# The modulation of the next token group, issued before the output projection of the current one

## The chip, the cores and the metric

The kernel runs as one program on all 8 cores of a Trainium2 chip. Each core computes a share of its own; the cores exchange nothing. The metric is the time of the slowest core on the device, in microseconds (us).

## The reference, cut to what matters

Four layers, alternately a convolution layer (layers 0 and 2) and an attention layer (1 and 3), are applied to two kinds of tokens with the same weights.

```python
for i in range(4):
    shift, scale, gate = split(silu(cond) @ ada_w[i] + ada_b[i], 3)
    h = x * rsqrt(mean(x * x) + eps) * norm_g[i] * (1 + scale) + shift     # "modulation"
    if i % 2 == 0:                                                         # conv layer
        a, b, z = split(h @ conv_w_in, 3)
        u = depthwise_conv31(a * sigmoid(b)) + dw_b
        out = (silu(layer_norm(u)) * silu(z)) @ conv_w_out                 # output projection
    else:                                                                  # attention layer
        q, k, v, z = split(h @ na_w_in, 4)
        out = (attention(q, k, v) * silu(z)) @ na_w_out                    # output projection
    x = x + gate * out
y = x * rsqrt(mean(x * x) + eps) * final_g                                 # final norm
```

Sample tokens (a latent grid of 64 columns) attend to a neighbourhood of 8 x 16 and 512 cached context keys; prompt tokens attend to the 256 tokens of their own sequence. The two kinds never read each other, so within a layer their order is free.

## The kernel before

Each core holds two groups of tokens, features on the partitions (8 chunks of 128) and tokens along the free axis: the sample group S with 1664 tokens (26 grid rows, of which some are computed on two cores) in tiles of 512, 512, 512 and 128, and the prompt group P with 512 tokens in two tiles of 256. Both residuals stay in SBUF in f32 (XS, XP). The loop at L727 goes over the layers, and in each layer over S and then P; every such stage ends with `S.barrier()`, at which every engine waits for all engines and for all DMAs issued so far.

A stage begins with `modulate` (L331). For each tile, `rms_rstd` (L315) has ScalarE square the 8 chunks into the 8 slots of SQ (L318) and TensorE add them up over the partitions with a matrix of ones (L322, 8 matmuls into one PSUM bank); ScalarE takes the root (L326), VectorE the reciprocal (L328). Then VectorE multiplies each chunk by the scale and the reciprocal into one of 6 temporaries (L337), and ScalarE adds the shift and writes the bf16 input HT of the stage (L340). HT is one buffer for both groups.

A conv stage (L373) then computes two projections per feature chunk (L392) and their gated product (L398), lets POOL build the diagonal matrices DG of the 31 taps (L400), and runs the convolution on TensorE (L411). LayerNorm sums follow (L427 squares into SQ, L432 means, L435 sums of squares), then the z projection (L348) with its SiLU and product on ScalarE and VectorE (L455 to L465). An attention stage (L471) runs eight pairs of heads, each with its projections (L348, L555), scores, softmax, transposition (L642), copies (L650, L653) and value product (L668). Both end with `out_proj` (L356): 8 output chunks times the tiles, 8 matmuls each (L365) into one of four PSUM banks, and an evacuation on VectorE that adds the gated result to the residual (L368).

Nothing plans the order: each engine gets its instructions in the order of the program text, and a wait on a semaphore ahead of an instruction holds back all that follows on that engine. The helper `S.op` works out these waits from the names read and written. Weights come through three buffers; `wnext` (L237) issues on POOL's queue the load that is two blocks ahead, as soon as the block before the current one has been read, so POOL's own work (U memsets, DG) and the loads share one queue. The blocks of `ada_w`, from which the shifts, scales and gates of later layers come, are taken one by one behind the convolutions of layer 0 (`ada_step`), and the last two at the start of layer 1.

After the last layer the final norm runs for S and then for P: `rms_rstd`, a product on VectorE into a temporary (L747), and an output DMA from there.

Of the kernel before, what the change touches and what calls it, by code (L numbers as in the profile page):

```python
# [7 lines left out]
BF16 = mybir.dt.bfloat16  # L8
ALU = mybir.AluOpType
AF = mybir.ActivationFunctionType  # L10
# [5 lines left out]
NCH = 8  # L16
# [3 lines left out]
TP = 512  # L20
# [125 lines left out]
def build_program(depth=DEPTH, sched=None):  # L146
# [34 lines left out]
    with ExitStack() as st:  # L181
# [12 lines left out]
        SQ = sb("SQ", [128, NCH, 512], BF16)  # L194
        NT = 6
# [119 lines left out]
        def rms_rstd(g, t0, nt, xr):  # L315
            Xg = X[g.gi]
            for c in range(NCH):
                S.op("act", lambda e, c=c: e.activation(out=SQ[:, c, :nt], in_=Xg[:, c, t0:t0 + nt], func=AF.Square),  # L318
                     R=[xr(c)], W=[("SQ", c)])
            ps, pk = statps()  # L320
            for c in range(NCH):
                S.op("pe", lambda e, c=c: e.matmul(ps[:, :nt], lhsT=ONES[:], rhs=SQ[:, c, :nt],  # L322
                                                    start=(c == 0), stop=(c == NCH - 1)),
                     R=["ONES", ("SQ", c)], W=[pk])
            t1, k1 = tmpr()
            S.op("act", lambda e: e.activation(out=t1[:, :nt], in_=ps[:, :nt], func=AF.Sqrt, bias=EPSB[:, 0:1], scale=1.0),  # L326
                 R=[pk, "EPSB"], W=[k1])
            S.op("dve", lambda e: e.reciprocal(out=t1[:, :nt], in_=t1[:, :nt]), R=[k1], W=[k1])  # L328
            return t1, k1

        def modulate(g, i):  # L331
            Xg = X[g.gi]
            for ti, (t0, nt) in enumerate(g.tiles):
                t1, k1 = rms_rstd(g, t0, nt, lambda c: ("X", g.gi, c))
                for c in range(NCH):
                    t2, k2 = tmp()
# [3 lines left out]
                    S.op("act", lambda e, c=c, t2=t2: e.activation(  # L340
                        out=HT[:, c, t0:t0 + nt], in_=t2[:, :nt], func=AF.Identity,
                        bias=MODS[:, i, g.v, c:c + 1], scale=1.0), R=[k2, ("MODS", i)], W=[("HT", c, ti)])

        def proj_mm(wb, wk, col0, g, ti):
            t0, nt = g.tiles[ti]
            ps, pk = projps()
            for c in range(NCH):
                S.op("pe", lambda e, c=c: e.matmul(ps[:, :nt], lhsT=wb[:, c, col0:col0 + 128], rhs=HT[:, c, t0:t0 + nt],  # L348
                                                    start=(c == 0), stop=(c == NCH - 1)),
                     R=[wk, ("HT", c, ti)], W=[pk])  # L350
            return ps, pk, t0, nt, ti
# [21 lines left out]
        def conv_layer(i, g, lst):  # L373
# [8 lines left out]
            modulate(g, i)  # L382

            def glu(n):
                wb, wk = wnext([(0, 256, "cab", j * 8 + n, 0)])
                ub = n % 2
                for ti, (t0, nt) in enumerate(g.tiles):
                    pa, ka = projps()
                    pb, kb = projps()
                    for (ps, pk, col0) in ((pa, ka, 0), (pb, kb, 128)):  # L390
                        for c in range(NCH):
                            S.op("pe", lambda e, c=c, ps=ps, col0=col0: e.matmul(  # L392
                                ps[:, :nt], lhsT=wb[:, c, col0:col0 + 128], rhs=HT[:, c, t0:t0 + nt],
                                start=(c == 0), stop=(c == NCH - 1)), R=[wk, ("HT", c, ti)], W=[pk])
# [30 lines left out]
            for ti, (t0, nt) in enumerate(g.tiles):  # L425
                for c in range(NCH):
                    S.op("act", lambda e, c=c: e.activation(out=SQ[:, c, :nt], in_=GT[:, c, t0:t0 + nt], func=AF.Square),  # L427
                         R=[("GT", c, ti)], W=[("SQ", c)])
# [5 lines left out]
                for c in range(NCH):  # L434
                    S.op("pe", lambda e, c=c: e.matmul(pq[:, :nt], lhsT=ONES[:], rhs=SQ[:, c, :nt],  # L435
                                                        start=(c == 0), stop=(c == NCH - 1)), R=["ONES", ("SQ", c)], W=[kq])
# [31 lines left out]

            out_proj(g, i, "cwout", j)

        def na_layer(i, g, lst):  # L471
# [27 lines left out]
            modulate(g, i)  # L499
# [4 lines left out]
            def pair_body(n, filler):  # L504
# [39 lines left out]
                for (VV, off, vname) in ((V0, 0, "V0"),):  # L544
# [5 lines left out]
                    for q0 in range(0, len(blocks), 4):  # L550
                        quad = blocks[q0:q0 + 4]
                        ps, pk = projps()
                        for qi, (b, t0, m) in enumerate(quad):
                            for c in range(NCH):
                                S.op("pe", lambda e, c=c, qi=qi, t0=t0, m=m: e.matmul(  # L555
                                    ps[:m, qi * 128:(qi + 1) * 128], lhsT=HT[:, c, t0:t0 + m], rhs=wb[:, c, 256:384],
                                    start=(c == 0), stop=(c == NCH - 1)),
                                    R=[wk] + [("HT", c, x) for x in g.tis(t0, m)], W=[pk])
# [164 lines left out]

            out_proj(g, i, "nwout", j)

        groups = [g_ for g_ in [GS, GP] if g_.name in DBG.get('groups', 'SP')]
        for i in range(depth):  # L727
            for g in groups:
                ada_flush(i)
                if i % 2 == 1:  # L730
                    while len(ada_q) % 6:
                        ada_step()
                with ExitStack() as lst:
                    if i % 2 == 0:
                        conv_layer(i, g, lst)
                    else:
                        na_layer(i, g, lst)
                    S.barrier()

        for g in groups:  # L740
            Xg = X[g.gi]
            y_d = ysT_d if g.gi == 0 else ypT_d
            for ti, (t0, nt) in enumerate(g.tiles):
                t1, k1 = rms_rstd(g, t0, nt, lambda c: ("X", g.gi, c))
                for c in range(NCH):
# [4 lines left out]
                    S.dma("sp", tsem[k2[1]], y_d[c * 128:(c + 1) * 128, t0:t0 + nt], t2[:, :nt], R=[k2])  # L750
        S.barrier()
# [97 lines left out]
```

How the kernel before makes its waits and increments, by code:

```python
    def _wait(self, e, semkey, val):  # L43
        kid = semkey if isinstance(semkey, str) else semkey[2]
        if e == "pe" and semkey == "pe":
            return
        if self.waited[e].get(kid, 0) >= val:
            return
        self.waited[e][kid] = val
        sem = self.sem[semkey] if isinstance(semkey, str) else semkey[1]
        self.eng[e].wait_ge(sem, val)
# [25 lines left out]
    def op(self, e, fn, R=(), W=()):  # L77
        self._deps(e, R, W)
        ins = fn(self.eng[e])
        self.cnt[e] += 1
        ins.then_inc(self.sem[e], 1)
        self._commit((e, self.cnt[e]), R, W)
        return ins
# [8 lines left out]
    def dma(self, q, semkey, out, in_, R=(), W=()):  # L92
        self._deps(q, R, W)
        ins = self.eng[q].dma_start(out=out, in_=in_)
        self.dma_cnt[semkey[2]] += 16
        ins.then_inc(semkey[1], 16)
        self._commit((semkey, self.dma_cnt[semkey[2]]), R, W)
        return ins
```

## Time and profile before

| | |
|---|---|
| median of 3 runs (lowest, highest) | 3513.5 us (3512.47, 3516.8) |
| the profiled execution: its time, its span | 3515.87 us, 3514.3 us |
| spans of the 8 cores in it | 3506.1 to 3514.3 us |
| mean granted TensorE clock of the profiled core | 0.910 |
| busy: TensorE matmul, VectorE, ScalarE, POOL | 76%, 45%, 41%, 25% of the span |
| DMA, mean over the span | 42 GB/s |

The profile is one execution, taken on the slowest core. Times in its rows are us from the start of the span. PE is TensorE's matmuls, PEld its weight loads, DVE is VectorE, ACT ScalarE, POOL GpSimd, SP the queue of the output DMAs. A row of the timeline gives the start, the time that it covers, the engine, the line, the operation with output and input, how often it was merged (x8), and in brackets the idle time just before it and what ended it. PEclk is the granted TensorE clock, 1.00 for 2.4 GHz and 0.50 for 1.2 GHz.

### The profile page before, as it was taken

The numbers are of one execution on the slowest core, as the hardware profiler recorded it, in microseconds if no ns is written. First come the engines' busy times: TensorE is split into PE (matmuls) and PEld (weight loads), VectorE is DVE, ScalarE is ACT, GpSimd is POOL, SyncE is SP. The second block draws the span as 40 slices with busy tenths as digits, with TensorE's granted clock in tenths as the row PEclk, the third lists the DMA queues.
The fourth block names the chain that finished last, engine by engine and source line by source line (L and its number), as shares of the span: only waits on it lengthen the run. The fifth ranks groups of instructions, "written<-read, shape, count | busy, mean of one in ns | idle before, by whom it ended". The sixth has DMA issues, their size and how long they took to land.

```text
span 3514.3 us, 84351 instructions; the slowest of 8 cores (3506.1 to 3514.3 us)
## 1 busy us (share of the span) xinstructions
PE 2657.3 (76%) x26000; PEld 1540.0 (44%) x26000; DVE 1584.3 (45%) x2413; ACT 1452.0 (41%) x2913; POOL 872.2 (25%) x1293
## 2 busy tenths in 40 slices
PE   1699868947777877876659996795687787888664
PEld 0244424724444444444424442383344444444442
DVE  0300264156666666653340006505666666665336
ACT  0411342246555555534441115224655555553443
POOL 1121102512233322213412210160133333321240
PEclk9999998969999999997779999897899999999786
DMA  9133312950111111123311110144011111111342
GB/s 193 27 43 49 49 19 39 137 84 7 24 25 24 25 24 24 19 38 61 73 19 25 19 25 13 19 68 60 6 24 25 25 24 25 24 19 26 64 80 105
DMA packets 156072, 147.36 MB, mean 42 GB/s; under 512 B 14192, under 2 KB 148464, under 8 KB 155632
## 3 DMA queue, kind: packets, MB, share of 16 engines
q0 software_dynamic: 129680, 108.83, 21.6%
q1 hardware_dynamic: 25952, 33.14, 3.2%
q8 instruction: 218, 3.57, 0.4%
q14 instruction: 222, 1.82, 0.2%
HBM read 226.91 MB, written 17.30 MB: 69 GB/s over the span
## 4 chain that ended last, share of the span: by engine, by line
PE 64%; ACT 10%; DVE 9%; issue 7%; POOL 4%; DMA 4%; SPq 1%; ACTq 0%; POOLq 0%; DVEq 0%
PE PS L411 13%; PE PS L348 11%; PE PS L642 8%; PE PS L365 6%; PE PS L392 6%; PE PS L668 5%; PE PS L598 4%; PE PS L555 4%; POOL DD L635 3%; ACT P L627 3%; PE PS L322 2%; ACT HT L340 2%; PE PS L604 2%; DVE TR L328 2%; ACT T L462 2%
## 5 line engine op out<-in xcount | busy, mean ns | idle before, releaser
L623 DVE TENSOR_REDUCE ST<-PS 128x1 f32<-128x1024 f32 (+1 forms) x544 | 560.4, 1035 | 251.3 <-PE PS L609 107.3
L627 ACT ACTIVATE P<-PS,ST 128x1024 bf16<-128x1024 f32 (+1 forms) x544 | 523.0, 962 | 285.1 <-DVE ST L623 160.1
L348 PE MATMUL PS<-HT,WB 128*128 128x512 bf16 (+2 forms) x3072 | 568.4, 345 | 77.2 <-ACT T L455 71.2
L633 POOL TENSOR_TENSOR ST<-ST,NEG 128x1 f32<-128x1 f32 x544 | 298.3, 548 | 1023.1 <-ACT P L627 1020.4
L642 PE MATMUL PS<-DD,P 128*128 128x128 bf16 x3584 | 309.6, 227 | 284.1 <-POOL DD L635 221.3
L411 PE MATMUL PS<-U,DG 128*128 128x512 bf16 (+2 forms) x2976 | 463.3, 317 | 13.5 <-DVE U L398 13.5
L348 PEld LDWEIGHTS PS<-HT,WB 128*128 128x128 bf16 x3072 | 295.9, 106 | 324.9 <-issue 147.0
L642 PEld LDWEIGHTS PS<-DD,P 128*128 128x128 bf16 x3584 | 218.0, 100 | 487.3 <-issue 481.1
L650 ACT ACTIVATE PT<-PS 128x512 bf16<-128x512 f32 (+1 forms) x544 | 296.6, 545 | 196.6 <-PE PS L642 183.1
L411 PEld LDWEIGHTS PS<-U,DG 128*128 128x128 bf16 x2976 | 268.5, 97 | 205.6 <-issue 15.6
L653 DVE CAST PT<-PS 128x512 bf16<-128x512 f32 x416 | 285.3, 686 | 65.8 <-PE PS L668 39.8
L635 POOL TENSOR_TENSOR DD<-IDB,ST 128x128 bf16<-128x128 bf16 x544 | 216.8, 399 | 289.3 <-PE PS L609 92.3
L398 DVE TENSOR_TENSOR U<-PS,T 128x512 bf16<-128x512 f32 (+1 forms) x96 | 51.7, 538 | 524.1 <-PE PS L392 490.7
L365 PE MATMUL PS<-GT,WB 128*128 128x512 bf16 (+2 forms) x1536 | 254.2, 329 | 25.7 <-DVE GT L465 19.0
L598 PE MATMUL PS<-KT,QT 64*64 64x512 bf16 (+1 forms) x1088 | 214.9, 396 | 66.1 <-ACT P L627 65.2
L392 PE MATMUL PS<-HT,WB 128*128 128x512 bf16 (+2 forms) x1536 | 253.1, 325 | 6.7 <-DVE U L398 2.3
L400 POOL TENSOR_TENSOR DG<-IDB,DWW 128x3968 bf16<-128x3968 bf16 x32 | 218.4, 6824 | 145.8 <-PE PS L392 145.4
L322 PE MATMUL PS<-SQ,ONES 128*128 128x512 bf16 (+2 forms) x240 | 91.3, 436 | 210.9 <-ACT SQ L318 207.8
L414 ACT ACTIVATE GT<-PS,PVEC 128x512 bf16<-128x512 f32 (+1 forms) x96 | 54.0, 563 | 422.0 <-PE PS L411 385.6
L668 PE MATMUL PS<-PT,V 128*64 128x64 bf16 x3840 | 170.1, 207 | 53.0 <-ACT PT L650 52.8
L365 PEld LDWEIGHTS PS<-GT,WB 128*128 128x128 bf16 x1536 | 144.6, 101 | 134.7 <-issue 38.9
L392 PEld LDWEIGHTS PS<-HT,WB 128*128 128x128 bf16 x1536 | 142.5, 100 | 112.9 <-issue 15.7
(77 smaller groups left out, 2746.4 us busy)
## 6 DMA issues: line engine op xcount, KB each, us to landing
WB<-nwp POOLq DMA_DIRECT2D x32, 1024.0 KB, 10.0
WB<-ada_w POOLq DMA_DIRECT2D x24, 1024.0 KB, 10.4
WB<-cab POOLq DMA_DIRECT2D x32, 512.0 KB, 6.2
WB<-cz POOLq DMA_DIRECT2D x8, 1024.0 KB, 9.4
WB<-conv_w_out POOLq DMA_DIRECT2D x8, 1024.0 KB, 9.1
WB<-na_w_out POOLq DMA_DIRECT2D x8, 1024.0 KB, 8.8
XS<-xsT SPq DMA_DIRECT2D x1, 6656.0 KB, 25.4
ysT<-T SPq DMA_DIRECT2D x24, 256.0 KB, 2.3
```

The costliest lines, as they stand in the source:

```text
L348: S.op("pe", lambda e, c=c: e.matmul(ps[:, :nt], lhsT=wb[:, c, col0:col0 + 128], rhs=HT[:, c, t0:t0 + nt], start=(c == 0), stop=(c == NCH ...
L365: S.op("pe", lambda e, n=n: e.matmul(ps[:, :nt], lhsT=wb[:, n, jm * 128:(jm + 1) * 128], rhs=GT[:, n, t0:t0 + nt], start=(n == 0), stop=(n ...
L392: S.op("pe", lambda e, c=c, ps=ps, col0=col0: e.matmul(ps[:, :nt], lhsT=wb[:, c, col0:col0 + 128], rhs=HT[:, c, t0:t0 + nt], start=(c == 0 ...
L411: S.op("pe", lambda e, k=k: e.matmul(ps[:, :nt], lhsT=DG[ub][:, k, :], rhs=U[ub][:, uo + k - 15:uo + k - 15 + nt], start=(k == 0), stop=(k ...
L598: S.op("pe", lambda e, lo=lo, hi=hi, tp=tp: e.matmul(sp_[lo:hi, 0:nkl], lhsT=QT[lo:hi, q0:q0 + 64], rhs=KT[lo:hi, k0:k0 + nkl], start=True ...
L623: S.op("dve", lambda e: e.reduce_max(out=stt[:, 0:1], in_=sp_[:, 0:nk], axis=AX.X, negate=True), R=rsk, W=[stk])
L627: S.op("act", lambda e: e.activation(out=P_[:, 0:nk], in_=sp_[:, 0:nk], func=AF.Exp, bias=stt[:, 0:1], scale=1.0, accum_out=stt[:, 2:3]), ...
L633: S.op("pool", lambda e: e.tensor_tensor(out=stt[:, 3:4], in0=stt[:, 2:3], in1=NEG1[:], op=ALU.pow), R=[smk, "NEG1"], W=[("RS", ui % 2)])
L635: S.op("pool", lambda e: e.tensor_tensor(out=DD[ui % 2][:], in0=IDB[:], in1=stt[:, 3:4].to_broadcast([128, 128]), op=ALU.mult), R=["IDB", ...
L642: S.op("pe", lambda e, jj=jj: e.matmul(PS[2][:, jj * 128:(jj + 1) * 128], lhsT=P_[:, jj * 128:(jj + 1) * 128], rhs=DD[ui % 2][:], start=Tr ...
L650: S.op("act", lambda e: e.activation(out=PT_[:, 0:h0], in_=PS[2][:, 0:h0], func=AF.Copy), R=[("PS", 2, 0)], W=[(ptk, 0)])
L668: S.op("pe", lambda e, vv=vv, b=b, jj=jj, lo=lo, hi=hi, ci=ci: e.matmul(ap_[lo:hi, slot * 64:(slot + 1) * 64], lhsT=vv[:, b, lo:hi], rhs=P ...
```

## The change

The stage no longer modulates its own input. `modulate` of the *next* stage is called by a hook just ahead of the current stage's `out_proj`: P's modulation of layer i in S's stage of layer i, S's modulation of layer i+1 in P's stage of layer i, and S's final norm in P's last stage. The two groups get HT buffers of their own. To make room for the second one, the 8 slots of squares become a ring of 2, with square and matmul issued in turn, and the temporaries go from 6 to 5.

```diff
-        SQ = sb("SQ", [128, NCH, 512], BF16)
-        NT = 6
+        SQR = [sb("SQ%d" % k, [128, 512], BF16) for k in range(2)]
+        HTP = sb("HTP", [128, NCH, TP], BF16)
+        HTG = {0: HT, 1: HTP}
+        NT = 5
...
         def rms_rstd(g, t0, nt, xr):
-            for c in range(NCH):
-                S.op("act", ... activation(out=SQ[:, c, :nt], in_=Xg[:, c, t0:t0 + nt], func=AF.Square), W=[("SQ", c)])
             ps, pk = statps()
             for c in range(NCH):
-                S.op("pe", ... matmul(ps[:, :nt], lhsT=ONES[:], rhs=SQ[:, c, :nt], ...), R=["ONES", ("SQ", c)], W=[pk])
+                sq = SQR[c % 2]
+                S.op("act", ... activation(out=sq[:, :nt], in_=Xg[:, c, t0:t0 + nt], func=AF.Square), W=[("SQ", c % 2)])
+                S.op("pe", ... matmul(ps[:, :nt], lhsT=ONES[:], rhs=sq[:, :nt], ...), R=["ONES", ("SQ", c % 2)], W=[pk])
...
         def modulate(g, i):                       # and every reader of HT likewise
-                        out=HT[:, c, t0:t0 + nt], ...  W=[("HT", c, ti)])
+                        out=HTG[g.gi][:, c, t0:t0 + nt], ...  W=[("HT", g.gi, c, ti)])
...
             for ti, (t0, nt) in enumerate(g.tiles):          # LayerNorm sums of a conv layer
-                for c in range(NCH):
-                    S.op("act", ... activation(out=SQ[:, c, :nt], in_=GT[...], func=AF.Square), W=[("SQ", c)])
                 pm, km = statps()
                 pq, kq = statps()
                 for c in range(NCH):
                     S.op("pe", ... matmul(pm[:, :nt], lhsT=ONES[:], rhs=GT[...], ...), W=[km])
                 for c in range(NCH):
-                    S.op("pe", ... matmul(pq[:, :nt], lhsT=ONES[:], rhs=SQ[:, c, :nt], ...), R=["ONES", ("SQ", c)], W=[kq])
+                    sq = SQR[c % 2]
+                    S.op("act", ... activation(out=sq[:, :nt], in_=GT[...], func=AF.Square), W=[("SQ", c % 2)])
+                    S.op("pe", ... matmul(pq[:, :nt], lhsT=ONES[:], rhs=sq[:, :nt], ...), R=["ONES", ("SQ", c % 2)], W=[kq])
...
-            modulate(g, i)                        # at the start of conv_layer and of na_layer
...
+            hook()                                # in conv_layer and in na_layer
             out_proj(g, i, ...)
...
+        def run_layer(i, g, hook):
+            ada_flush(i)
+            if i % 2 == 1:
+                while len(ada_q) % 6:
+                    ada_step()
+            with ExitStack() as lst:
+                if i % 2 == 0:
+                    conv_layer(i, g, lst, hook)
+                else:
+                    na_layer(i, g, lst, hook)
+                S.barrier()
...
+            modulate(GS, 0)
+            for i in range(depth):
+                run_layer(i, GS, lambda i=i: modulate(GP, i))
+                def hook_p(i=i):
+                    if i + 1 < depth:
+                        ada_flush(i + 1)
+                        modulate(GS, i + 1)
+                    else:
+                        final_norm(GS)
+                run_layer(i, GP, hook_p)
+            final_norm(GP)
```

## Rows read from the trace of the kernel before

**Rows 1.** page, part 4: chain that ended last, shares of the span by line
```profile
PE PS L411 13%; PE PS L348 11%; PE PS L642 8%; PE PS L365 6%; PE PS L392 6%; PE PS L668 5%; PE PS L598 4%; PE PS L555 4%; POOL DD L635 3%; ACT P L627 3%; PE PS L322 2%; ACT HT L340 2%; PE PS L604 2%; DVE TR L328 2%; ACT T L462 2%
```

**Rows 2.** waits of TensorE, whole span: engine, line, waited for, us, times, longest
```profile
PE PS L322 <- ACT SQ L318: 207.8, 28, 12.6
```

**Rows 3.** timeline, layer 1 to 2: start, us, engine, line, operation, [idle before, releaser]
```profile
1764.55 15.89 PE L365 MATMUL PS<-GT,WB 128*128 128x256 bf16 x128
...
1781.53 4.26 ACT L318 ACTIVATE SQ<-XS 128x512 bf16<-128x512 f32 x8 [17.38 <-DVE XP L368]
...
1830.96 5.28 PE L392 MATMUL PS<-HT,WB 128*128 128x512 bf16 x19
```

**Rows 4.** chain in order of time, same boundary: start us, us, what
```profile
1785.94 0.39 PE PS L322
...
1786.39 1.28 ACT L326
...
1796.78 0.73 ACT HT L340
...
1798.07 0.62 ACT SQ L318
```

**Rows 5.** timeline of the second 512-column tile of the first modulation
```profile
95.87 4.25 ACT L318 ACTIVATE SQ<-XS 128x512 bf16<-128x512 f32 x8
...
96.63 4.22 PE L322 MATMUL PS<-SQ,ONES 128*128 128x512 bf16 x8 [12.56 <-ACT SQ L318]
...
100.95 0.69 ACT L326 ACTIVATE TR<-PS,EPSB 128x512 f32<-128x512 f32 x1 [0.83 <-PE PS L322]
```

**Rows 6.** windows of a later tile and of LayerNorm sums: busy times, PEclk, DMA
```profile
780.00:784.50 4.50, 4.22 (x8) 0.83 (x8) 0.00 (x0) 3.67 (x8) 0.00 (x0) 0.50 0.02 4
...
411.00:415.00 4.00, 3.75 (x36) 1.69 (x34) 0.00 (x0) 4.00 (x9) 0.87 (x1) 1.00 0.00 0
```

**Rows 7.** timeline, LayerNorm sums of the first conv layer, first tile
```profile
411.13 4.25 ACT L427 ACTIVATE SQ<-GT 128x512 bf16<-128x512 bf16 x8
...
413.13 2.77 PE L435 MATMUL PS<-SQ,ONES 128*128 128x512 bf16 x8
```

**Rows 8.** timeline, sample to prompt group in layer 1
```profile
1567.66 2.56 ACT L318 ACTIVATE SQ<-XP 128x256 bf16<-128x256 f32 x8 [49.15 <-DVE XS L368]
...
1581.19 4.08 PE L348 MATMUL PS<-HT,WB 128*128 128x256 bf16 x24
...
1588.35 1.28 ACT L537 ACT_TABLE_LOAD   x1
...
1590.78 1.03 PE L348 MATMUL PS<-HT,WB 128*128 128x256 bf16 x8 [0.65 <-DVE SZ L538]
```

**Rows 9.** chain in order of time, its output projection
```profile
1519.43 46.34 PE PS L365 x251
```

**Rows 10.** timeline, sample to prompt group in layer 0, ScalarE and POOL
```profile
571.83 2.56 ACT L318 ACTIVATE SQ<-XP 128x256 bf16<-128x256 f32 x8 [43.43 <-DVE XS L368]
...
596.50 0.94 POOL L94 DMA_DIRECT2D WB<-cab  x1 [15.95 <-PE PS L392]
```

**Rows 11.** timeline, prompt to sample group, layer 0 to 1
```profile
730.62 14.09 PE L365 MATMUL PS<-GT,WB 128*128 128x256 bf16 x113 [0.27 <-DVE GT L465]
...
747.50 0.87 POOL L94 DMA_DIRECT2D WB<-nwp  x1 [8.35 <-PE PS L293]
```

**Rows 12.** DMA issues of one kind: KB each, median us to landing
```profile
WB<-nwp POOLq DMA_DIRECT2D x32, 1024.0 KB, 10.0
```

**Rows 13.** timeline, the two final norms
```profile
3463.35 4.26 ACT L318 ACTIVATE SQ<-XS 128x512 bf16<-128x512 f32 x8 [18.27 <-DVE XP L368]
...
3470.40 3.35 DVE L328 RECIPROCAL TR<-TR 128x512 f32<-128x512 f32 x1 [7.47 <-ACT TR L326]
...
3482.35 1.66 PE L322 MATMUL PS<-SQ,ONES 128*128 128x128 bf16 x8 [1.62 <-ACT SQ L318]
...
3501.30 1.75 DVE L328 RECIPROCAL TR<-TR 128x256 f32<-128x256 f32 x1
```

More of the change, by code:

```diff
@@ L371, in out_proj, with conv_layer @@
                             R=[pk, ("GATE", i), ("X", g.gi, m)], W=[("X", g.gi, m)])
-        def conv_layer(i, g, lst):
+        def conv_layer(i, g, lst, hook):
             j = i // 2
@@ L434, in conv_layer @@
                 for c in range(NCH):
-                    S.op("pe", lambda e, c=c: e.matmul(pq[:, :nt], lhsT=ONES[:], rhs=SQ[:, c, :nt],
-                                                        start=(c == 0), stop=(c == NCH - 1)), R=["ONES", ("SQ", c)], W=[kq])
+                    sq = SQR[c % 2]
+                    S.op("act", lambda e, c=c, sq=sq: e.activation(out=sq[:, :nt], in_=GT[:, c, t0:t0 + nt], func=AF.Square),
+                         R=[("GT", c, ti)], W=[("SQ", c % 2)])
+                    S.op("pe", lambda e, c=c, sq=sq: e.matmul(pq[:, :nt], lhsT=ONES[:], rhs=sq[:, :nt],
+                                                              start=(c == 0), stop=(c == NCH - 1)), R=["ONES", ("SQ", c % 2)], W=[kq])
                 S.op("act", lambda e: e.activation(out=MR[:, 0, t0:t0 + nt], in_=pm[:, :nt], func=AF.Copy), R=[km], W=[("MR", 0, ti)])
@@ L467, in conv_layer, with na_layer @@
                         proj_fm(wb, wk, jn * 128, g, ti, evac)
+            hook()
             out_proj(g, i, "cwout", j)
-        def na_layer(i, g, lst):
+        def na_layer(i, g, lst, hook):
             j = i // 2
@@ L498, in na_layer @@
             if DBG.get('mem'): print('NA mem remaining', g.name, nc.sbuf_bytes_remaining)
-            modulate(g, i)
             kos = {"k": 0}
@@ L722, in na_layer, with final_norm @@
             state["pool"] = PP_ALL
+            hook()
             out_proj(g, i, "nwout", j)
[L726 to L740, printed above, removed]
+        def final_norm(g):
             Xg = X[g.gi]
@@ L750, in build_program @@
                     S.dma("sp", tsem[k2[1]], y_d[c * 128:(c + 1) * 128, t0:t0 + nt], t2[:, :nt], R=[k2])
+        groups = [g_ for g_ in [GS, GP] if g_.name in DBG.get('groups', 'SP')]
+        both = (len(groups) == 2)
+        def run_layer(i, g, hook):
[9 more added lines that the diff above has]
+                S.barrier()
+        if depth == 0:
+            for g in groups:
+                final_norm(g)
+        elif not both:
+            g = groups[0]
+            for i in range(depth):
+                modulate(g, i)
+                run_layer(i, g, lambda: None)
+            final_norm(g)
+        else:
+            modulate(GS, 0)
+            for i in range(depth):
+                run_layer(i, GS, lambda i=i: modulate(GP, i))
[3 more added lines that the diff above has]
+                        modulate(GS, i + 1)
+                    else:
+                        final_norm(GS)
+                run_layer(i, GP, hook_p)
+            final_norm(GP)
         S.barrier()
```

28 lines of the change are left out of this document (13 added, 15 removed).

## The prediction

> **What bounds the kernel now.** I first read the chain that ended last: two thirds of its largest shares are TensorE lines, but three lines of it belong to the normalisation stages, L322 (the sums of squares), L340 and the reciprocal L328, 2% each [rows 1]. The waits say what these stages cost TensorE: it stood idle 207.8 us in 28 waits ahead of L322, for the squares of ScalarE [rows 2]. Then the timeline of one boundary, from the prompt group of layer 1 to the sample group of layer 2 [rows 3]: ScalarE is done with the attention at 1764.15 (17.38 of idle before its row at 1781.53), the output projection L365 runs 1764.55 to 1780.4, the first square starts at 1781.53, and the first matmul of the new layer at 1830.96. These 49.4 us are four tiles in series: squares, sums, square root, reciprocal, eight products, eight shifts, and only then the next tile's squares, since ScalarE takes them in program order.
>
> The row that decides the forecast is the last one. The first matmul of the new layer, L392, reads only tile 0, whose HT was complete at 1797.5 [rows 4], 33 us earlier; yet it started only behind the last tile's sums, L322, which stand ahead of it in TensorE's queue. So TensorE takes matmuls in program order, and what matters is where the sums stand in that order. The hook puts them *ahead* of the output projection. The projection then waits for all tiles' sums just as the new layer did: the idle stage changes its place, and only what follows the last sum (root, reciprocal, products, shifts of the last tile) comes beside the projection. That is long for the prompt group (tiles of 256 and 256), short for the sample group (last tile 128), where TensorE already had tile 0 to work on.
>
> **Part 1: the ring of two squares.** Eight squares used to be written into eight slots, 0.52 us apart ((4.25 - 0.62) / 7, with 0.62 for a single one [rows 4]), with the sums behind them [rows 5]. Now square c+2 waits until the matmul of square c has read its slot. One round: square start to matmul start 0.76 (95.87 to 96.63); last matmul start (96.63 + 7 x 0.52 = 100.27) to ScalarE's next start at 100.95, 0.68. So 1.44 us for two squares in place of 1.04; from first to last square 3 x 1.44 + 0.52 = 4.84 in place of 3.64, **1.2 us more a tile**. That row ran at the lower TensorE clock; with the clock at its upper level the matmul came back after 0.45 (1785.94 to 1786.39 [rows 4]), the round is 1.21 and the tile loses 0.5. The granted clock is 0.50 in a later tile of a normalisation stage and 1.00 in the LayerNorm sums [rows 6]; a first tile, right behind TensorE work, I take at the upper level. Narrow tiles have shorter instructions and shorter spacing; I take them like the wide ones.
> - Start of the kernel: all eight squares of the first tile waited for the first weights, now only two are ready: 1.8, and three tiles at 1.2: 5.4.
> - A sample hook 0.5 + 3 x 1.2 = 4.1; a prompt hook 2.0 (between 1.0 and 2.4).
> - LayerNorm of the conv layers: the squares started at 411.13 and ran to the end while the means were summed; their sums began at 413.13 [rows 7]. Now square 2 starts only at 413.13 + 0.45, the last one at 413.58 + 2 x 1.21 + 0.52 = 416.5 in place of 414.8: 1.75. The next tiles 0.5, 0.5 and 0.9: 3.7 for a sample stage, 2.2 for a prompt one, two of each: **11.8** (16 at the lower clock; below 11.8 only if squares and sums still ran apart, which two slots exclude).
>
> **Part 2: the seven hooks.** Each is the time from ScalarE's last work of the stage to the first work of the next, before and after.
> - *Prompt to sample, layer 1 to 2*: before 1764.15 to 1830.96 = 66.8. After: 49.4 + 4.1 (sums) + 15.9 (projection, cold start in both) + 1.0 (last evacuation and barrier) - 1.6 (the first twelve or so matmuls of the new layer no longer start at half clock) = 68.8: **+2**.
> - *Layer 2 to 3*: the same, but 15 of the 128 projection matmuls ran beside the end of the z stage (113 took 14.09 [rows 11], 128 take 15.89): **+4**.
> - *Layer 0 to 1*: the same 4, and a load comes into the open. Two ada blocks stand between the barrier and the first nwp block, so that block is issued only behind the barrier (747.50 [rows 11]) and used to land beside the modulation. It takes 10.0 us [rows 12] and nothing now covers it: 10.5 with the issue, 1.6 of the warm start lost, about 1 hidden by the ada matmuls: **+15** (+11 if it lands in 6, +22 if the two blocks behind it slow it).
> - *Sample to prompt, layers 1 and 3 (attention)*: before, from the end of ScalarE's last copy, 1518.51 (49.15 before its row at 1567.66), to the z matmuls of the second tile at 1590.78 = 72.3 [rows 8]. After: 13.5 (1567.66 to 1581.19) + 2.0 + 46.7 (the projection: 251 of its 256 matmuls take 46.34 [rows 9]) + 1.6 (to the barrier's end) + 5.1 (24 matmuls of tile 0, 2.6 at full clock, then the table load 1.28 and 1.2 for tanh and evacuation, an estimate) = 68.9: **-3.4 each**, the overlap that the change is after. VectorE's last reciprocal and products, some 5.6 us, stand ahead of the projection's evacuations; four PSUM banks, 32 matmuls at 46.7 / 256 = 0.18, 5.8 us, cover them.
> - *Layer 0, conv*: the matrices DG and the weight loads share POOL's queue. Before, the third cab load was issued at 596.50, and from there each step of that stage waits for its load. After: ScalarE's last work 528.40 (571.83 - 43.43 [rows 10]) + 13.5 + 2.0 + 46.7 + 1.3 + 8.7 (memsets, a load and DG behind the barrier, 571.83 to 580.55, from where POOL idled 15.95 until the cab issue) = 600.6: **+4**. DG was hidden by the modulation, and now it isn't. In layer 2, without ada blocks, I take half: **+2**.
>
> The Trainium skill prices such a load otherwise: "DMA: Bandwidth & Descriptors", section "Anatomy of one DMA — SWDGE (gpsimd) path", gives about 2.0 us and the bytes at 436 GB/s, an estimate of 4.4 us for 1024 KB. By it the sum would be 5.6 us lower. The trace's 10.0 decides.
>
> **Part 3: the tail.** The sample group's final norm now precedes the last projection. It is VectorE's: first to last reciprocal 3470.40 to 3501.30, 30.9 us, with the last sums of the sample group from 3482.35 on [rows 13]. After: squares from 3445.1 (3463.35 - 18.27), first reciprocal 8.3 later (7.1 before, and the ring) at 3453.4, VectorE free at 3484.3, or 3487.3 since five temporaries in place of six wait longer for the output DMAs. TensorE gets past the sums at about 3471, fills four banks and stops until VectorE comes; then 12 more tiles, about 12.5 us, the barrier, and the prompt norm: 13.0 from its first reciprocal to the span's end, and 4 to 5 for squares and sums ahead of it (an estimate): about 3518, **+4** (between -4 and +9). The projection's 17 us vanish behind a VectorE that stands between it and its evacuation.
>
> **Sum**: 5.4 + 11.8 + 2 + 4 + 15 - 6.8 + 4 + 2 + 4 = **41 us**. The profiled execution took 3515.87 (span 3514.3), 2.4 above the median 3513.5; it becomes 3557, the median **3555**. Of the 41, the ring is 37.5 (5.4 + 11.8 + 12.3 + 8.0): without it the moves would come out nearly even. All tiles at the upper clock give 8 less, all at the lower 6 more; loads and tail 10 either way.
>
> **Rivals.**
> - *The overlap is real* (faster). At each boundary TensorE works through the projection while ScalarE and VectorE modulate. Three sample hooks hide 15.9, four prompt hooks 17.5 (13.5 and its ring, with what follows): 118 off the sum, 3437. It decides from 6 us of hidden TensorE work a boundary on (41 / 7). For it: VectorE and ScalarE are idle through most of the projection. Against it: rows 3, TensorE did not pass the sums although its operands were there. The Trainium skill, "Perfetto Trace Analysis", section "Optimization Strategy", says that interleaving stages with different limits may help; by that rule this rival would hold, but here the order inside one queue stands against it.
> - *The ring is free* (no change). If ScalarE's spacing didn't suffer, 3517. It would need the matmul's answer in 0.28 us; the shortest in the rows is 0.45.
> - *More is uncovered* (slower still). LayerNorm and first tiles at the lower clock (+6), the nwp block late (+7), the tail's DMAs (+5): 3573; and each layer's start would show TensorE waiting for weights.
>
> **Chances.** The forecast 0.78, its own range 3538 to 3570; the overlap 0.05; the free ring 0.07; more uncovered 0.10. The range 3525 to 3585 takes in the forecast's and most of the last. A measurement of this kernel tells 0.2% (7 us) from no change: slower by more 0.90, within it 0.05, faster 0.05.
>
> **What would show it.** After: L392 and L348 start within 2 us of the barrier, except in layer 1's sample group, where they wait about 10 us for nwp; the projection L365 waits behind L322 for 13 to 55 us at each boundary; L318 squares no longer 0.52 apart but in pairs of 1.2 to 1.5; TensorE's wait for squares grows from 207.8 us towards 300 in many more waits. The forecast is wrong if L365 matmuls lie between the sums of two tiles, if pairs of squares come every 1.1 us, or if the prompt boundaries of layers 1 and 3 gain more than 6 us each.

## The result, and the profile after

The changed kernel takes 3576.69 us (median of 10 runs) where the kernel before, on the same chip, takes 3519.41 us: ratio 1.0166, 95% interval 1.0154 to 1.0178, some 58 us slower. In some executions one half of the chip shows a lower clock and takes some per cent longer; the ratios compare the other executions. The profiled execution took 3572.41 us (span 3570.9), 56.6 us of span more than before. The forecast was 41.5 us more, 3555, with a range of 3525 to 3585; on its base of 3513.5 the measured ratio makes 3572.

The changed kernel's waits of TensorE, as in [rows 2] (engine, line, waited for, us, times, longest). L324 is the line of the sums after the change, L435 that of the LayerNorm's sums of squares:

```profile
PE PS L324 <- ACT SQ L322: 258.1, 117, 12.7
...
PE PS L435 <- ACT SQ L433: 23.7, 40, 2.3
```

At the normalisations TensorE waits 50 us longer for squares, in 117 waits in place of 28, and at the LayerNorm 8 us longer (23.7 in place of 15.7, in 40 waits in place of 8): the wait was not removed but grew and was cut into more pieces. Where it stands shows in the timeline of the boundary of [rows 3], layer 1 to 2, changed kernel:

```profile
1798.28 1.14 ACT L322 ACTIVATE SQ<-XS 128x512 bf16<-128x512 f32 x2
...
1799.05 1.10 PE L324 MATMUL PS<-SQ,ONES 128*128 128x512 bf16 x2 [0.20 <-ACT SQ L322]
...
1799.73 1.15 ACT L322 ACTIVATE SQ<-XS 128x512 bf16<-128x512 f32 x2 [0.30 <-PE PS L324]
...
1852.84 0.46 PE L324 MATMUL PS<-SQ,ONES 128*128 128x128 bf16 x2 [0.35 <-ACT SQ L322]
...
1853.27 15.27 PE L367 MATMUL PS<-GT,WB 128*128 128x256 bf16 x128
...
1869.87 5.34 PE L392 MATMUL PS<-HT,WB 128*128 128x512 bf16 x24 [1.32 <-DVE XP L370]
```

Not one matmul of the output projection L367 lies between the sums of two tiles. It starts 0.43 us after the last pair of sums began, 55 us after the first square, and then the new layer starts 1.3 us behind its last evacuation: projection and modulation have changed places and still stand in series. The squares come in pairs 1.45 us apart (1798.28, 1799.73), each pair released by a sum.

At the start of layer 1 the load that was expected in the open is there (changed kernel, answer to [rows 11]):

```profile
821.45 1.84 PE L295 MATMUL PS<-SCT,WB 128*128 128x2 bf16 x64 [2.43 <-DMA WB<-ada_w]
...
821.84 0.87 POOL L94 DMA_DIRECT2D WB<-nwp  x1 [8.39 <-PE PS L295]
...
832.65 2.72 PE L350 MATMUL PS<-HT,WB 128*128 128x512 bf16 x6 [9.36 <-DMA WB<-nwp]
```

In the tail (answer to [rows 13]) the projection gets past the sums, fills four banks with 32 matmuls and stops, as forecast, until VectorE has finished the final norm's products (L734):

```profile
3524.31 5.52 PE L367 MATMUL PS<-GT,WB 128*128 128x256 bf16 x32
...
3537.68 2.05 DVE L370 SCALAR_TENSOR_TENSOR XP<-PS,GATE,XP 128x256 f32<-128x256 f32 x4
...
3538.30 6.88 PE L367 MATMUL PS<-GT,WB 128*128 128x256 bf16 x46 [8.47 <-DVE XP L370]
```

### The profile page after: what moved, and what is told of

It reads as the page before. It is cut to its first block, busy times and chain, and to the rows that moved or that the text cites. A ratio compares the mean times of both kernels' runs of the same rounds, so it can differ in the third digit from the quotient of the medians.

```text
span 3570.9 us, 84607 instructions; the slowest of 8 cores (3562.1 to 3570.9 us)
## 1 busy us (share of the span) xinstructions
PE 2665.2 (75%) x26000; PEld 1538.6 (43%) x26000; DVE 1581.0 (44%) x2413; ACT 1466.5 (41%) x2913; POOL 872.2 (24%) x1293
## 4 chain that ended last, share of the span: by engine, by line
PE 64%; ACT 10%; DVE 8%; issue 7%; POOL 5%; DMA 4%; SPq 1%; ACTq 0%; POOLq 0%; DVEq 0%
PE PS L411 13%; PE PS L350 11%; PE PS L642 8%; PE PS L367 7%; PE PS L392 6%; PE PS L668 5%; PE PS L598 4%; PE PS L555 3%; POOL DD L635 3%; ACT P L627 3%; PE PS L604 2%; ACT T L462 2%; PE PS L324 2%; DVE TR L330 2%; ACT SQ L322 2%
## 5 line engine op out<-in xcount | busy, mean ns | idle before, releaser
L350 PE MATMUL PS<-HT,WB 128*128 128x512 bf16 (+1 forms) x2048 | 401.7, 357 | 62.6 <-ACT T L455 50.0
L350 PEld LDWEIGHTS PS<-HT,WB 128*128 128x128 bf16 x2048 | 184.2, 101 | 278.3 <-issue 121.6
L324 PE MATMUL PS<-SQ,ONES 128*128 128x512 bf16 (+2 forms) x240 | 101.7, 457 | 258.4 <-ACT SQ L322 258.1
L398 DVE TENSOR_TENSOR U<-PS,T 128x512 bf16<-128x512 f32 (+1 forms) x96 | 51.6, 538 | 535.7 <-PE PS L392 495.6
L367 PE MATMUL PS<-GT,WB 128*128 128x512 bf16 (+2 forms) x1536 | 254.1, 331 | 8.5 <-DVE XP L370 8.5
L367 PEld LDWEIGHTS PS<-GT,WB 128*128 128x128 bf16 x1536 | 145.6, 102 | 116.3 <-issue 18.7
L392 PE MATMUL PS<-HT,WB 128*128 128x512 bf16 (+1 forms) x1024 | 184.9, 342 | 3.0 <-DVE U L398 1.7
L350 PE MATMUL PS<-HTP,WB 128*128 128x256 bf16 x1024 | 162.5, 316 | 20.3 <-ACT T L455 16.1
```

What stands on the lines that cost most here:

```text
L367: S.op("pe", lambda e, n=n: e.matmul(ps[:, :nt], lhsT=wb[:, n, jm * 128:(jm + 1) * 128], rhs=GT[:, n, t0:t0 + nt], start=(n == 0), stop=(n ...
L392: S.op("pe", lambda e, c=c, ps=ps, col0=col0: e.matmul(ps[:, :nt], lhsT=wb[:, c, col0:col0 + 128], rhs=HTG[g.gi][:, c, t0:t0 + nt], start= ...
```

## Experiments

A time given for a kernel below is its ratio to before times 3519 us. The theory: TensorE takes its matmuls in program order, so the hook moves the idle stage and overlaps nothing, and the two square slots are what costs. The first four kernels take the change apart.

**The ring alone** (kernel before, hook not moved):

```
-  for c: square(c) -> SQ[:, c]          # eight slots
-  for c: sum(SQ[:, c])
+  for c: square(c) -> SQR[c % 2]; sum(SQR[c % 2])
```

> The kernel before with one part of the change alone: two 1 KB square slots in place of eight, the sums interleaved with the squares; modulation stays at the head of its layer. Theory (the ring is most of the loss, because with two slots ScalarE and TensorE hand each pair of chunks to and fro, and the seams moved by the hook add little): 3519 plus the ring terms that the two traces show, start 5.4, four LayerNorm stages about 15, three modulations of the sample group 5.3 each, four of the prompt group about 2.5 each, final norms about 4 = 3519 + 50 = 3569, range 3558 to 3578. Rival (the ring is hidden, the loss is the seams: weights loaded late, DG, output DMAs): 3519 to 3532.

Ratio to before 1.013 (1.0103 to 1.0156), 46 us. The ring costs by itself most of what the change costs.

**The hook alone** (changed kernel, eight slots in buffers that are dead by then):

```
-  sq = SQR[c % 2]
+  sq = slots[c]      # DG after the convolution; QT, KT, SZ after the attention; GT at both ends
```

> The changed kernel with eight square slots again at every place (they lie in buffers that are dead at that time: the diagonals after the convolution, Q and K after the attention, GT before layer 0 and after the last layer); the hook stays where the change puts it. Theory (ring is the loss): the ring terms go, what stays are the seams, weights of layer 1 late +11, first glu weights of layer 0 prompt behind DG +4, tail +2, less the earlier weight loads at the two attention seams: 3525 to 3540. Rival (the seams are the loss): 3560 to 3577. If both parts add, the loss here and that of the ring alone make 58 together.

Ratio 1.0005 (0.9993 to 1.0016): 2 us, no difference that can be measured, and 57 us (0.0161 x 3519) less than with the ring. The hook neither gains nor loses, and the ring is the loss. The difference is known to some 6 us either way. 46 and 2 make 48, not 58; the intervals (36 to 55, and -2 to 6) reach to 61, so the times don't show an extra loss of the two together. The traces show where the ring costs. In us, core 5 of both: from the start of the first to the start of the last sum of each modulation, and in a conv stage from the first of the means to the end of the last sum of squares:

```
                               changed            eight slots
first modulation                53.7               48.1
sample hooks, layers 0, 1, 2    53.7 54.0 53.7     48.6 48.8 48.6
prompt hooks, layers 0 to 3     15.4 15.3 15.4 15.4  12.8 12.4 12.8 12.2
sample final norm               24.9               19.8
prompt final norm                7.9                5.6
LayerNorm sums, 4 conv stages   29.7 11.1 29.7 11.7  24.2 8.5 25.0 9.3
```

The differences are 5.6, 15.4, 11.3, 5.0, 2.3 and, for the LayerNorm, 15.1: some 55 us. Of these 4.4 come back behind the sample group's final norm (from its last sum to the prompt group's first 28.5 us, with eight slots 32.9), so that some 50 of the 57 have a place. The same sums in the ring alone and in the kernel before (core 5) differ by 5.6, 15.6, 7.0, 2.2 for both final norms and 14.8: 45 of the 46. So with the hook the ring costs the prompt group's modulations 4 us more. One tile of 512 columns, first in the changed kernel, then with eight slots (L338 is the square there):

```profile
1816.25 1.13 ACT L322 ACTIVATE SQ<-XS 128x512 bf16<-128x512 f32 x2
...
1817.01 1.10 PE L324 MATMUL PS<-SQ,ONES 128*128 128x512 bf16 x2 [12.50 <-ACT SQ L322]
...
1817.69 1.15 ACT L322 ACTIVATE SQ<-XS 128x512 bf16<-128x512 f32 x2 [0.31 <-PE PS L324]
```

```profile
1788.88 1.13 ACT L338 ACTIVATE QT<-XS 128x512 bf16<-128x512 f32 x2
...
1789.63 1.11 PE L340 MATMUL PS<-QT,ONES 128*128 128x512 bf16 x2 [12.50 <-ACT QT L338]
1789.92 1.13 ACT L338 ACTIVATE KT<-XS 128x512 bf16<-128x512 f32 x2
```

A pair of squares starts every 1.44 us in the one and every 1.04 us in the other, and both sums take the same time: only the wait for the slot (0.31 before the third square) is new.

**The two leftover ada blocks earlier** (changed kernel):

```
   conv(n); ada_step()
+  if i == 0 and g is GS and n < 2: ada_step()
```

> The changed kernel with the last two blocks of ada_w computed in the first two chunks of layer 0's sample group, not between the two groups at the start of layer 1. Theory (nwp waits only because these two 1 MB loads stand ahead of it in a three-buffer order, after the out projection): the 9.4 us wait and the two blocks' own 9 to 14 us at that seam go, 3577 - 15 = 3562, range 3555 to 3570. Rival (the weights are late for another reason, the load itself is slow behind the barrier): a gain under 4 us, 3573 to 3578.

Ratio 1.0139 (1.0112 to 1.0166), 9.5 us less than the changed kernel, with intervals that overlap: by the times the gain can be anything from none to 20 us, the expected 15 among them. In the trace the first nwp block still waits, though 3.69 us in place of 9.36, since it is issued only when the projection has freed its buffer:

```profile
818.73 0.88 POOL L94 DMA_DIRECT2D WB<-nwp  x1 [71.16 <-PE PS L367]
...
828.87 11.34 PE L350 MATMUL PS<-HT,WB 128*128 128x512 bf16 x44 [3.69 <-DMA WB<-nwp]
```

**Pieces between the units of the projection** (eight slots, hook as a list of pieces):

```
   for each unit of out_proj: 8 matmuls; evacuation
+      take(pieces)    # a tile's squares | its sums | product + shift
```

> The changed kernel with the pieces of the next modulation (squares of a tile, its sums, a product with its shift) put between the units of the out projection in program order, with eight slots as in the run before this one. Theory (the sums stood ahead of the out projection on TensorE, which works in program order, so nothing overlapped): each of the 4 prompt modulations (16 us) goes under the 46 us sample out projection, and of each of the 3 sample modulations and the final norm some 12 to 16 us go under the 16 us prompt out projection: 3577 - 45 (ring) - 64 - 56 = 3412, range 3390 to 3450. Rival (ScalarE and VectorE are what bound the seam, or the evacuations behind the products stall TensorE): 3480 to 3520.

Ratio 0.9706 (0.9681 to 0.973): 103 us faster than before, 3416 against 3412 expected, and 105 faster than the same eight slots with the hook in one piece. The same instructions, in another order. The seam of layer 0, sample to prompt (in this kernel L462 is the output projection, L373 the squares, L381 the sums, L493 the next layer):

```profile
515.78 1.67 PE L462 MATMUL PS<-GT,WB 128*128 128x512 bf16 x7 [1.75 <-ACT T L558]
...
526.17 2.23 ACT L373 ACTIVATE DG<-XP 128x256 bf16<-128x256 f32 x7
...
526.93 1.99 PE L381 MATMUL PS<-DG,ONES 128*128 128x256 bf16 x7
...
529.02 13.86 PE L462 MATMUL PS<-GT,WB 128*128 128x512 bf16 x72
...
542.72 0.93 PE L381 MATMUL PS<-DG,ONES 128*128 128x256 bf16 x7
...
543.59 26.57 PE L462 MATMUL PS<-GT,WB 128*128 128x512 bf16 x152
...
571.54 3.65 PE L493 MATMUL PS<-HTP,WB 128*128 128x256 bf16 x32 [1.38 <-DVE XS L465]
```

The sums now stand between stretches of the projection, and the projection started under the end of the z stage. That settles that the order of the instructions kept the change from overlapping, and not the amount of work on ScalarE or VectorE. The pieces change the order on those two engines as well (a tile's squares now come ahead of the products and shifts of the tile before), so the share of TensorE's queue alone isn't split off.

**Filler matmuls behind each sum** (changed kernel):

```
   sum(sq)
+  for _ in range(3): matmul(PS[3][:, 512:640], ONES, IDB)   # read by nobody
```

> The changed kernel with three matmuls of 128 columns, whose result nobody reads, behind every sum of a square. Theory (part of the ring's price is TensorE's clock: with two slots TensorE has little to do and falls to the lower level, a round of two chunks takes 1.46 us there and 1.25 us where it stood at the upper level): the rounds fall to 1.25 to 1.3 us and the mean sums before the squares in the LayerNorm from 3.1 to 3.5 us to 1.9 us: some 60 to 100 rounds by 0.2 us and 12 tiles by 1 to 1.5 us, 3577 - 28 = 3549, range 3540 to 3562. Rival (the round is the hand-over between the engines, whatever the clock): the round stays at 1.45 us or grows, 3575 to 3590.

Ratio 1.0167 (1.0152 to 1.0181): no change. The means of the second LayerNorm tile ran at 1.89 us in place of 3.10 (changed kernel first, then this one, where L432 are the means and L436 the squares):

```profile
422.96 3.10 PE L429 MATMUL PS<-GT,ONES 128*128 128x512 bf16 x8
```

```profile
423.52 1.89 PE L432 MATMUL PS<-GT,ONES 128*128 128x512 bf16 x8
...
428.52 4.12 ACT L436 ACTIVATE SQ<-GT 128x512 bf16<-128x512 bf16 x6 [0.41 <-PE PS L438]
```

But in the tile behind them the six remaining squares still took 4.12 us, 0.69 apart, where eight slots give 0.52: the fillers stand ahead of the next sum. What the clock gave, the fillers took, so how much of the ring's price is the clock is left open by this run.

**The LayerNorm's squares alone in eight slots** (changed kernel):

```
-  sq = SQR[c % 2]        # in the LayerNorm loop only
+  sq = dgf[:, c*512:(c+1)*512] if c < 7 else SQR[0]
```

> The changed kernel with the LayerNorm's squares alone in eight slots (the dead diagonals); the modulations keep the ring of two. Theory (the four LayerNorm stages pay 5.5, 2.6, 4.7 and about 3 us for the ring, the rest of it is in the modulations): 3577 - 16 = 3561, range 3556 to 3566. Rival (the LayerNorm's ring is hidden behind its other work): 3573 to 3578.

Ratio 1.0143 (1.0129 to 1.0157), 8 us less than the changed kernel (2 to 15 by the two intervals); 16 were expected. The trace is nearer to what was expected: the LayerNorm sums take 24.3, 8.5, 25.0 and 9.3 us (core 5), 15.0 less than in the changed kernel and the same as with eight slots everywhere.

**Three slots** (the kernel with eight, its list of slots cut to three):

```
+  slots = slots[:3]
```

> The changed kernel with three square slots at every place. Theory (a slot's turn, square, hand-over, sum, hand-over, takes 1.46 us, and ScalarE makes a square in 0.57 us: three slots give 0.49 us per square, less than ScalarE needs, so the ring no longer binds): the same as with eight slots, 3517 to 3528. Rival (what is lost is that squares no longer run a tile ahead of the sums, so that depth counts up to eight): 3540 to 3560.

Ratio 1.0059 (1.0043 to 1.0075): 21 us slower than before, 19 more than eight slots, 38 less than two. The 3540 is the lower end of the rival's range, but neither theory holds whole. The wide tiles are cured: here all eight squares of a tile run without a wait (L339, L341 are squares and sums), but in the LayerNorm (L452, L454) the first tile's squares stop behind the means, and 128-column tiles wait at every third:

```profile
96.84 4.25 ACT L339 ACTIVATE GT<-XS 128x512 bf16<-128x512 f32 x8
...
97.60 4.23 PE L341 MATMUL PS<-GT,ONES 128*128 128x512 bf16 x8 [12.51 <-ACT GT L339]
...
414.07 2.71 ACT L452 ACTIVATE DG<-GT 128x512 bf16<-128x512 bf16 x5 [0.82 <-PE PS L454]
...
435.82 0.71 ACT L452 ACTIVATE DG<-GT 128x128 bf16<-128x128 bf16 x3 [0.16 <-PE PS L454]
```

By the measure of the table (core 5) three slots cost 10 us of these 19: 6.7 in the modulations and final norms, 3.4 in the LayerNorm. The rest has no place found.

The last four kernels ask how far the overlap goes. **The modulation inside the layer before**:

```
   conv(n): after its first tile, n = 0 to 4
+      take(early, 9)      # sums, root, next tile's squares, 8 products with shifts
   attention of the prompt group, after each step
+      take(early, 1)      # one instruction or product with shift
```

> From the interleaved kernel on: the modulation of the next group isn't put into the out projection but into the layer before it, where its input has long been complete. Prompt group: between two tiles of the sample group's convolution, or in the projections of its second head pair; sample group: one tile per chunk of the prompt group's convolution, or one instruction at a time between the steps of the prompt group's attention; final norm of the sample group likewise in the last layer; the two leftover ada_w blocks in the first layer. Theory (idle time of TensorE at the seams is what the modulation costs, and these stages have room: in the prompt attention ScalarE is busy 91 of 190 us): the 33 us per sample modulation that the interleaved kernel still shows after the out projection go, 3 times, some 10 of the final norm and 10 at the layer 1 seam, against 10 to 30 us more in the two prompt attentions: 3417 - 120 + 20 = 3317, range 3295 to 3360. Rival (the prompt attention is one chain of waits, each instruction put into it lengthens it by its whole time, 47 us on ScalarE twice): 3380 to 3420.

Ratio 0.989 (0.9854 to 0.9925), 3480: better than before, but 64 us behind the pieces in the projection, and worse than either theory. The prompt attention of layer 1 grew by 25 us (end of one output projection to end of the next, 234 in place of 209), about what it hid: the next such stretch was 27 us shorter (436, 463). The prompt convolutions grew by 37 and 48 us. In them (core 5; L398 product, L501 the diagonals on GpSimd, L493 the next glu):

```profile
605.49 12.50 DVE L398 SCALAR_TENSOR_TENSOR T<-XS,AMOD,TR 128x512 f32<-128x512 f32 x8
...
606.62 6.83 POOL L501 TENSOR_TENSOR DG<-IDB,DWW 128x3968 bf16<-128x3968 bf16 x1
...
619.31 1.87 PE L493 MATMUL PS<-HTP,WB 128*128 128x256 bf16 x8 [9.75 <-ACT GT L535]
```

Eight products take 12.5 us where they take 5.4 elsewhere; the 7 us more are about the length of the GpSimd instruction beside them.

**The reciprocal root in PSUM** (the kernel just shown):

```
-  reciprocal(out=t1, in_=t1)          # SBUF
+  reciprocal(out=ps, in_=t1)          # the PSUM bank of the sums; products read it there
```

> The kernel with the early modulation, with one edit: the reciprocal root of each tile is written to PSUM and the products read it there, so that a product has one operand in SBUF in place of two. In the early kernel eight products took 12.8 us where they take 5.4 us elsewhere, and stood still while GpSimd wrote the convolution's diagonals (6.8 us each), though VectorE's products with a PSUM operand ran through. Theory (a VectorE product with two SBUF operands and a GpSimd instruction shut each other out; that is why the two prompt convolutions grew by 37 and 48 us): the products go back to 5 to 6 us and the prompt convolutions to within 5 to 15 us of the interleaved kernel's, 3481 - 65 = 3416, range 3390 to 3440. Rival (the products are late for another reason, the operands' place changes nothing): 3470 to 3490.

Ratio 0.9712 (0.9697 to 0.9726), 3418 against 3416 expected. The same products, with the same diagonals beside them:

```profile
604.43 5.35 DVE L398 SCALAR_TENSOR_TENSOR T<-XS,AMOD,PS 128x512 f32<-128x512 f32 x8
...
605.49 6.83 POOL L501 TENSOR_TENSOR DG<-IDB,DWW 128x3968 bf16<-128x3968 bf16 x1
...
611.11 1.87 PE L493 MATMUL PS<-HTP,WB 128*128 128x256 bf16 x8 [4.01 <-ACT GT L535]
```

One operand's place is worth some 63 us here (49 to 76 by the two intervals). In the traces (core 5 of both, from the end of one output projection to the end of the next) the two prompt convolutions give back 22.8 and 22.0 of it; they stay some 14 and 25 us longer than in the kernel with pieces in the projection, where 5 to 15 were expected. The Trainium skill, "SBUF — State Buffer", section "Who interferes with whom", says that a VectorE instruction with two SBUF inputs contends with a GpSimd instruction that reads SBUF, and one with a single SBUF input, outside VectorE's 2-port modes, doesn't; 12.5 and 5.35 us agree.

**Both combined** (early in the prompt convolutions, in the projections elsewhere, reciprocal root in PSUM, ada blocks early):

```
   prompt conv:  take(early, 9) after the first tile of n = 0 to 4
   everywhere else: take(pieces) between units of out_proj
```

> The interleaved kernel with three edits: the last two ada_w blocks in the first layer, the sample group's modulation in the two prompt convolutions at an early point (one tile per chunk) with its reciprocal root in PSUM, everything else in the out projections as there. Theory: 3416 - 10 (seam of layer 1) - 2 x 33 (modulations that stood behind the prompt out projection) + 2 x 8 (longer prompt convolutions) = 3356, range 3335 to 3385. Rival (what the early place gains the prompt convolutions give back, as in the early kernel): 3395 to 3420.

Ratio 0.9681 (0.9665 to 0.9697), 3407: the rival's number. The products no longer stall, but a chunk of the prompt convolution takes 21.1 us (604.84 to 625.97, glu to glu; L493 is the glu, L522 the convolution's evacuation), 12.0 in the kernel with pieces in the projection (575.95 to 587.98):

```profile
604.84 2.78 PE L493 MATMUL PS<-HTP,WB 128*128 128x256 bf16 x24
...
607.29 5.33 ACT L404 ACTIVATE HT<-T,MODS 128x512 bf16<-128x512 f32 x8 [0.33 <-DVE T L398]
...
612.53 0.46 ACT L522 ACTIVATE GT<-PS,PVEC 128x256 bf16<-128x256 f32 x1
...
613.13 1.87 PE L493 MATMUL PS<-HTP,WB 128*128 128x256 bf16 x8 [5.51 <-ACT GT L522]
...
625.97 2.78 PE L493 MATMUL PS<-HTP,WB 128*128 128x256 bf16 x24
```

The evacuation stands behind eight shifts in ScalarE's queue, and TensorE waits 5.5 us for it: program order once more, on another engine.

**Smaller pieces** (the kernel just shown):

```
-  take(early, 9)     # at one point of each chunk
+  take(early, 3)     # after each tile of glu and convolution; single squares, quarter reciprocals
```

> The kernel of the run before this one, with the sample group's modulation spread over the whole prompt convolution: single squares, quarter reciprocals, product with shift, three of these after each tile of glu and convolution, in place of a tile's nine pieces at one point. Theory (ScalarE works in program order: the convolution's evacuation and the sigmoid stand behind 4.3 us of squares and 5.3 us of shifts, so each of the four chunks takes 21 us where it took 11.5 us): a chunk takes 12 to 14 us, the two prompt convolutions give back 10 to 20 us each, 3408 - 30 = 3378, range 3360 to 3392. Rival (the table loads of 1.28 us between sigmoid and root and the engines' own sums set the chunk, wherever the pieces stand): 3400 to 3415.

Ratio 0.9632 (0.9616 to 0.9648), 3390, inside the expected 3360 to 3392 and 17 us better than the coarse pieces. The two prompt convolutions give back 9.6 and 9.3 us of it (core 4, end of one output projection to the end of the next); 10 to 20 each were expected. A chunk without sums takes 12.0 us, glu to glu, with products, shifts and squares in it (core 4, L521 the convolution):

```profile
622.44 3.65 PE L493 MATMUL PS<-HTP,WB 128*128 128x256 bf16 x32
...
626.84 6.96 PE L521 MATMUL PS<-U,DG 128*128 128x256 bf16 x62 [0.74 <-DVE U L499]
...
634.43 1.91 PE L493 MATMUL PS<-HTP,WB 128*128 128x256 bf16 x16
```

The chunks that hold a tile's sums take longer, 19.3 us before this one and 14.7 and 15.4 behind it; with the coarse pieces it was 21.1, 20.7 and 19.3. The expected 12 to 14 us a chunk were too few.

This is the best kernel of the study: 3.7% under the one before, 5.3% under the changed one.

## Why the prediction was right, and where it was short

- *Program order on TensorE* held. The hook alone is worth 2 us (-2 to 6); the forecast, its 41.5 less the ring's 37.5, gave it 4. Putting the same instructions in pieces between the units of the projection made a gain of 103 us of it.
- *The rival "the overlap is real"* failed for this order. Its size was near for another one: it put the overlap at 118 us, and from the hook in one piece to the hook in pieces, both with eight slots, it is 105.
- *The ring* was mis-sized, and that is the term that was too small: 37.5, without the final norms, whose ring stood in the tail's 4. By the times it is 57 between the two kernels with the hook and 46 without it; the traces place some 50 and 45. A sample hook was put at 4.1 and costs 5.1 to 5.2, a prompt hook at 2.0 and costs 2.6 to 3.2, the four LayerNorms at 11.8 and cost 15.1; the final norms pay 7.3, of which 4.4 come back. The start was right (the first glu starts 134.06 in place of 128.70, 5.4).
- *The rival "more is uncovered"* named the reason for part of it: LayerNorm and first tiles at the lower clock, +6. The forecast took both at the upper one. It gave 16 for the LayerNorm at the lower clock, close to the 15.1. In the changed kernel the granted clock falls within the LayerNorm: 0.93 in its first tile, 0.69 and 0.54 in the next two (layer 0, sample group; busy times by engine, PEclk, DMA share, GB/s):

```profile
416.00:423.00 7.00, 5.36 (x43) 2.02 (x40) 0.08 (x1) 5.28 (x10) 0.87 (x1) 0.93 0.24 28
427.00:432.00 5.00, 3.51 (x8) 0.79 (x8) 2.95 (x1) 4.40 (x9) 0.00 (x0) 0.69 0.08 14
432.40:436.00 3.60, 3.60 (x11) 1.22 (x10) 2.58 (x3) 1.76 (x3) 0.00 (x0) 0.54 0.00 0
```

  That rival's 3573 is also where the time came out, 3572, just outside the forecast's own 3538 to 3570. But of its other two terms the nwp block's boundary was some 3 us late in place of 7, and the tail not at all in place of 5: that the number agrees is in part luck.
- Two assumptions made the hooks too cheap. The first tile was taken at the upper clock, "right behind TensorE work". In the kernel before it is, behind the projection: windows of the first tile's sums, layer 1 to 2, before and then after (busy times by engine, PEclk, DMA share, GB/s):

```profile
1781.50:1786.00 4.50, 2.70 (x8) 0.76 (x8) 0.00 (x0) 4.26 (x8) 4.45 (x4) 1.00 0.00 0
```

```profile
1785.00:1797.00 12.00, 6.27 (x50) 2.86 (x50) 3.02 (x8) 6.33 (x23) 7.30 (x16) 0.50 0.00 1
1798.00:1804.00 6.00, 4.32 (x16) 1.05 (x12) 0.69 (x1) 4.87 (x9) 0.28 (x1) 0.50 0.70 90
```

  The hook comes ahead of the projection, so what stands before its first tile is the end of the prompt attention, in which TensorE is busy 6.27 of 12 us at 0.50, and the tile stays at 1.2 GHz. With eight slots and the hook at the same place it stands at 0.50 too (1772.8 to 1777.0), so the clock goes with the place and not with the ring. The second: a narrow tile was given between 0.5 and 1.2 us, and the 256-column tiles lose more: a pair of their squares takes 1.03 in the ring (1564.63 to 1565.64 and on), 0.61 at ScalarE's own spacing with eight slots (1541.70, three squares to 1542.62, an estimate of 0.31 each), some 1.2 a tile.
- *The pair of squares* itself was right: forecast 1.44, measured 1.44 to 1.45 at the lower clock.
- *The first nwp block in the open* was right: the wait of 9.36 is there. The first projection L350 stands 35.9 us later than before (796.72 to 832.65), 17.6 of it from earlier stages (ScalarE is free at 747.54 in place of 729.95): 18.3 for that boundary, forecast 15.
- *Sample to prompt in layers 1 and 3* was to gain 3.4 each. From ScalarE's last copy to the z matmuls of the second tile it gained 2.3 and 1.8, and what follows gave it back: the copies into KO then wait 3.45 us for an output DMA, and the first scores wait 6.14, where they waited 4.07 before (changed kernel, answer to [rows 8]):

```profile
1622.35 1.03 PE L350 MATMUL PS<-HTP,WB 128*128 128x256 bf16 x8 [0.83 <-DVE SZ L538]
...
1627.31 0.28 ACT L566 ACTIVATE KO<-PS 128x128 f32<-128x128 f32 x1 [3.45 <-DMA nkT<-KO]
...
1631.64 0.42 PE L598 MATMUL PS<-KT,QT 64*64 64x256 bf16 x2 [6.14 <-ACT P L627]
```

  At the end of layer 1's prompt attention ScalarE is then 34.2 us late, as at its start (33.9). Why that DMA lands late stays open.
- *The tail* was right: the wait behind VectorE is 8.47 us, and the span's end moves 3.1 us more than ScalarE's last work before it (3445.08 to 3498.56); forecast 4.

Stage by stage, from ScalarE's last work ahead of one output projection to that of the next, the change adds (us, median of the 8 cores in each trace; within a stage the cores differ by up to 8 us, so single rows are rough):

| up to the end of | forecast | measured |
|---|---|---|
| layer 0, sample (start, LayerNorm) | 9.1 | 10.5 |
| layer 0, prompt (hook, LayerNorm) | 6.2 | 6.8 |
| layer 1, sample (hook, nwp load) | 15 | 15.0 |
| layer 1, prompt (hook) | -3.4 | 0.1 |
| layer 2, sample (hook, LayerNorm) | 5.7 | 7.2 |
| layer 2, prompt (hook, LayerNorm) | 4.2 | 5.3 |
| layer 3, sample (hook) | 4 | 7.1 |
| layer 3, prompt (hook) | -3.4 | 1.9 |
| tail | 4 | 3.0 |
| sum | 41.4 | 56.9 |

So the two prompt attentions make 8.8 of the 15.5 us beyond the forecast: the overlap that they were to gain was lost again, in part to the ring. Every other stage with a ring lies up to 3 us above its forecast, except the one with the load, which met its forecast although its boundary alone took 18.3, and the tail.

## What to carry to other kernels

To overlap two stages, put their instructions between each other in the program order of *every* engine that both use, in pieces about as long as the slack there; moving one whole stage ahead of the other only moved the idle time here. Before a buffer is cut to a ring, look for memory that is dead at that point: eight slots in dead buffers cost nothing that could be measured here, two cost some 57 us and three some 19. When work is moved beside GpSimd, look at how many of VectorE's operands lie in SBUF.

## What the runs showed of the hardware

- Eight VectorE products with two SBUF operands took 12.5 us beside one GpSimd instruction of 6.83 us, and 5.35 us with one of the operands in PSUM.
- The granted clock of a stage went with what stood ahead of it: the same first tile's sums ran at 1.00 behind the projection and at 0.50 behind the attention, with two slots and with eight.
- Three filler matmuls behind each sum brought the means of a LayerNorm tile from 3.10 to 1.89 us, and the kernel got no faster (ratio 1.0167 against 1.0166).
